# Stick-breaking attention: the mask moved into the scan, evictions shared anew, whole loads for keys and queries, and projection stores issued by ScalarE

### Which function is being tuned?

```python
def sb_block(q_blk, q_start, k, v, bias):
    # A[t,s] = sigmoid(z_ts) * prod_{s<j<t} (1 - sigmoid(z_tj)), strictly causal
    qb, s_len = q_blk.shape[1], k.shape[1]
    q_pos = q_start + jnp.arange(qb)
    valid = jnp.arange(s_len)[None, :] < q_pos[:, None]
    z = jnp.einsum('bqhd,bkhd->bhqk', q_blk, k) + bias[None, :, None, None]
    lneg = jnp.where(valid, jax.nn.log_sigmoid(-z), 0.0)
    suffix = lax.cumsum(lneg, axis=3, reverse=True) - lneg
    w = jnp.where(valid, jnp.exp(jax.nn.log_sigmoid(z) + suffix), 0.0)
    return jnp.einsum('bhqk,bkhd->bqhd', w, v)
...
kv = rmsnorm(h, g_kv) @ w_kv
proj = rmsnorm(h, g_norm_b[i]) @ w_in_b[i]
o = sb_attention(q, keys, vals, b_sb[i], pos0).reshape(Bn, T, SB_WIDTH) * jax.nn.silu(gate)
h = h + o.astype(h.dtype) @ w_out_b[i]
```

### Which lines change?

The mask: the constant `diag_mask` and its product go; a PSUM row `begin` holds zeros and, in its last 128 columns, an identity in 16-bit words, and the scan adds it, so that its product begins at the diagonal. Of every four evictions of the second head one goes to ScalarE, behind the first head's. The parts of keys and queries are stored in the order in which attention reads them, so that a pair's keys come in one load and a query group's in four contiguous ones; the first loads of attention, cut into 128 and 384 columns before, become whole. The turns of the first pair's keys and values stand two beats apart, and values wait for their own turn alone. The stores of both projections are issued by ScalarE and not by GpSimd. Beside this, two activation tables are loaded ahead, and one early load in the linear attention is issued later.

```diff
-    c.diag_mask = c.scope.sb("diag_mask", [P, P], BF16)
...
@@ project: scalar, after a block's evictions (gpsimd's store block goes; likewise in normalise_project)
+                if kind == "gate":
+                    act.wait_ge(gate_made, no * n_spans + n_spans)
+                else:
+                    act.wait_ge(copied, n * n_spans + n_spans)
+                act.wait_ge(gain_in, 16 * len(jobs))
+                _, _, _, dst, row = jobs[j]
+                act.dma_start(dst[ds(jb * P + row, P), :], out[:, b, :]).then_inc(stored[b], 16)
+                if kind == "parts":
+                    act.wait_ge(high_made, no * n_spans + n_spans)
+                    act.wait_ge(low_made, no * n_spans + n_spans)
+                    to = parts[j].rearrange("a u e p h n -> e h p (a u) n")
+                    for part, made in enumerate((high, low)):
+                        for h in range(2):
+                            act.dma_start(to[part, h, :, ds(jb * NCH, NCH), :],
+                                          made(0, SEQ).bitcast(F32)[h * HD:(h + 1) * HD, :].rearrange("p (u n) -> p u n", n=BANK)
+                                          ).then_inc(parts_stored, 16)
...
-            put(7 + m if pair == 0 else 40 * (pair - 1) + LAG + 1 + 2 * m, ("turn", pair, m))
+            put(6 + 2 * m if pair == 0 else 40 * (pair - 1) + LAG + 1 + 2 * m, ("turn", pair, m))
...
-        k2 = s.sb("k2", [P, 2, 2, SEQ])
+        k2 = s.sb("k2", [P, 2, NCH, 2, BANK])
...
+        o_ps, begin_words = s.ps("o_acc", [P, BANK]), s.ps("begin", [P, BANK])
+        begin = begin_words[:, :].bitcast(BF16)
...
+        def both_on_scalar(n):
+
+            return n % 4 == 3
...
             def load_k(pair):
-                for u in range(NCH):
-                    load_k_span(pair, u, 0, 4, in_k[pair % 2])
+                sp.dma_start(k2[:, pair % 2, :, :, :], k_parts[pair].rearrange("u e p h n -> (e p) u (h n)")
+                             ).then_inc(in_k[pair % 2], 16)
+            def load_first_k(u):
+                sp.dma_start(k2[:, 0, u, :, :], k_parts[0, u].rearrange("e p h n -> (e p) (h n)")).then_inc(in_first_k[u], 16)
             def load_q(pair, g):
                 for part, dst in enumerate((q_hi, q_lo)):
                     for half in range(2):
-                        sp.dma_start(dst[half * HD:(half + 1) * HD, g, :, :],
-                                     head_rows(part, q_parts + pair * P)[:, :, g * BANK:(g + 1) * BANK]
-                                     ).then_inc(in_q[g], 16)
+                        sp.dma_start(dst[half * HD:(half + 1) * HD, g, :, :], q_parts[pair, g, part]).then_inc(in_q[g], 16)
...
-            load_first_q(0, 0, 1)
-            load_first_k(0, 0, 1)
+            load_q(0, 0)
+            load_first_k(0)
             sp.dma_start(bias[:, 0, :], b_sb.unsqueeze(0).broadcast_to([P, NH])).then_inc(bias_in, 16)
-            load_first_q(2, 0, 1)
-            load_first_k(2, 0, 1)
-            load_first_q(0, 1, 4)
-            load_first_k(0, 1, 4)
-            load_first_q(2, 1, 4)
-            load_first_k(2, 1, 4)
+            load_q(0, 2)
+            load_first_k(2)
...
@@ tensor
-                if j == 4 * g + 3:
-                    pe.wait_ge(copied[1], turn_end[pair])
+                if j % 4 == 3:
+                    pe.wait_ge(copied[1], ring_no["turn", pair, j // 4] + 1)
...
-                if not carried:
-                    pe.matmul(z_ps[:, n % 2, size - P:size], c.ident_bf[:, :], c.diag_mask[:, :], start=True,
-                              stop=False, skip_group_check=True)
...
+            pe.wait_ge(begin_cleared, 1)
+            pe.transpose(begin[:, 1024 - P:1024], c.ident_bf[:, :], c.ident_bf[:, :]).then_inc(begin_made, 1)
...
@@ scalar
                     act.activation(wT[:, 0, n % 2, lo:BANK], wT_ps[:, 0, lo:BANK], ACT.Copy).then_inc(copied[0], 1)
+                    if both_on_scalar(n):
+                        act.wait_ge(turned[1], ring_no[(kind, pair, *x)] + 1)
+                        act.activation(wT[:, 1, n % 2, lo:BANK], wT_ps[:, 1, lo:BANK], ACT.Copy).then_inc(copied[1], 1)
...
@@ vector
+                if both_on_scalar(n):
+                    return
...
-                    dve.tensor_tensor_scan(passing, passing, zero[:, 0:1].broadcast_to([P, size]),
-                                           carry_of(t, h) if carried else rest[:, n % n_rest, 1024:1025],
-                                           ALU.mult, ALU.add).then_inc(scanned, 1)
+                        dve.tensor_tensor_scan(passing, passing, begin[:, 0:1].broadcast_to([P, size]),
+                                               carry_of(t, h), ALU.mult, ALU.add).then_inc(scanned, 1)
+                    else:
+                        dve.tensor_tensor_scan(passing, passing, begin[:, 1024 - size:1024][:, ::-1],
+                                               rest[:, n % n_rest, 1024:1025], ALU.mult, ALU.add).then_inc(scanned, 1)
...
@@ trunk
-    parts_b = [nc.dram_tensor(n, (2 * D, SEQ), F32).ap() for n in ("kq_hi", "kq_lo")]
+    k_parts = nc.dram_tensor("k_parts", (PAIRS, NCH, 2, HD, 2, BANK), F32).ap()
+    q_parts = nc.dram_tensor("q_parts", (PAIRS, NCH, 2, HD, 2, BANK), F32).ap()
+    parts_b = k_parts, q_parts
```

More of the change, by code:

```diff
@@ L115, in _ @@
         def _(pool):
-            for t in (c.ident, c.ident_bf, c.diag_mask):
+            for t in (c.ident, c.ident_bf):
                 pool.memset(t[:, :], 0.0).then_inc(zeroed, 1)
-            pool.wait_ge(zeroed, 3)
+            pool.wait_ge(zeroed, 2)
             for t in (c.ident, c.ident_bf):
@@ L207, in parts @@
                                    ACT.Copy).then_inc(x_hi_made, 1)
+            act.preload_act_table_set("sqrt_and_others")
             act.wait_ge(eps_set, 1)
@@ L231, in evict @@
                                    ACT.Sigmoid if gate else ACT.Copy).then_inc(copied, 1)
+                if gate:
+                    act.wait_ge(gate_made, (n - first_gate) * n_spans + n_spans)
+                else:
+                    act.wait_ge(copied, n * n_spans + n_spans)
+                act.wait_ge(gain_in, 32)
+                act.dma_start(dst[ds(n * P, width), :], out[0:width, b, :]).then_inc(stored[b], 16)
             evict(0, 0, 0, P, False, False)
             over_blocks(act, evict)
+            act.wait_ge(stored[0], 16 * (blocks // 2 + 1))
+            act.wait_ge(stored[1], 16 * (blocks // 2))
         @block.vector
@@ L324, in _ @@
             over_blocks(pe, step)
[L326 to L338, removed]
 def project(nc, c, name, xnT, jobs, parts, early):
@@ L420, in step @@
                         if q == 0 and from_tile(no, 1):
-                            act.wait_ge(parts_stored, no * 32)
+                            act.wait_ge(parts_stored, no * 64)
                         act.activation(high(at, size), acc[:, q, 0:size], ACT.Copy).then_inc(high_made, 1)
+                if kind == "gate":
+                    act.wait_ge(gate_made, no * n_spans + n_spans)
+                else:
+                    act.wait_ge(copied, n * n_spans + n_spans)
+                act.wait_ge(gain_in, 16 * len(jobs))
[10 more added lines that the diff above has]
+                                          ).then_inc(parts_stored, 16)
             over_blocks(act, step)
+            act.wait_ge(stored[0], 16 * (n_blocks // 2))
+            act.wait_ge(stored[1], 16 * (n_blocks // 2))
+            act.wait_ge(parts_stored, 64 * n_parts)
         @block.vector
@@ L495, in _ @@
             over_blocks(pe, step)
[L497 to L515, removed]
 def gla(nc, c, projT, w_alpha2, b_alpha, state_in, state_prompt, state_sample, o_out, sums, early):
@@ L658, in _ @@
             span(0, 3)
-            early.load(sp)
             sp.wait_ge(logit_cp, 5)
             gate_weights(1)
+            early.load(sp)
             def run(h, is_last):
@@ L1383, in prompt_attention @@
     k_rows, v_rows, g_rows = 0, D, 3 * D
-    k_parts, q_parts = 0, D
+    k_parts, q_parts = parts
     order = attention_schedule()
@@ L1434, in prompt_attention @@
         wT_ps = s.ps("wT_acc", [P, 2, BANK])
-        o_ps, zero = s.ps("o_acc", [P, BANK]), s.ps("zero", [P, BANK])
-        bias_in, setup = s.sem("bias_in"), s.sem("setup")
+        o_ps, begin_words = s.ps("o_acc", [P, BANK]), s.ps("begin", [P, BANK])
+        begin = begin_words[:, :].bitcast(BF16)
+        bias_in, setup, begin_cleared, begin_made = (s.sem(n) for n in ("bias_in", "setup", "begin_cleared", "begin_made"))
         in_k, in_q, in_raw_k, in_raw_v, in_g = s.sems("in_k", 2), s.sems("in_q", NCH), s.sems("in_raw_k", 2), s.sems("in_raw_v", 2), \
             s.sems("in_g", 2)
-        in_first_k, in_first_q = ({(u, lo): s.sem(f"{name}{u}_{lo}") for u, lo in pieces} for name, pieces in (
-            ("in_first_k", ((0, 0), (0, 1), (1, 0), (2, 0), (2, 1), (3, 0))), ("in_first_q", ((0, 0), (0, 1), (2, 0), (2, 1)))))
+        in_first_k = s.sems("in_first_k", NCH)
```

(71 more changed lines are left out.)

2 lines of the change are left out of this document (removed).

### What does the profiler show before the change?

The page is one execution under the profiler, slowest core; times in us unless marked ns, Lnnn a source line. Parts: engine busy times, 40 slices in busy tenths (PEclk is TensorE's granted clock), DMA queues, the critical chain, the costliest instruction groups (busy, mean ns, idle before and its releaser), DMA issues. The chain is left out here.

```text
span 3366.5 us, 49760 instructions
## 1 busy us (share of the span) xinstructions
PE 3155.3 (94%) x17836; PEld 2474.9 (74%) x17836; DVE 1661.5 (49%) x1967; ACT 1399.5 (42%) x2332; POOL 889.0 (26%) x936
## 2 busy tenths in 40 slices
PE   6999999799799799999999499999999999799998
PEld 6999999556588699999999355555555555466665
DVE  5111122387544411222222388998899897443442
ACT  5111111265311211112211278888888787344442
POOL 0000000254111000000000266776677675100000
PEclk8999999799899899999999699999999999899999
DMA  4122111455255421444431555343433410999995
GB/s 152 62 71 76 69 57 58 159 187 182 103 183 178 147 76 51 176 170 147 165 101 57 137 151 142 79 123 107 119 88 103 123 36 16 354 325 374 366 339 210
DMA packets 257393, 489.74 MB, mean 145 GB/s; under 512 B 27133, under 2 KB 142562, under 8 KB 245922
## 3 DMA queue, kind: packets, MB, share of 16 engines
q1 hardware_dynamic: 232450, 350.61, 32.3%
q0 software_dynamic: 24752, 136.63, 11.3%
HBM read 329.58 MB, written 157.59 MB: 145 GB/s over the span
## 5 line engine op out<-in xcount | busy, mean ns | idle before, releaser
L1736 POOL TENSOR_TENSOR att_w<-att_w,att_rest 128x1023 f32<-128x1023 f32 (+7 forms) x384 | 615.4, 1606 | 303.0 <-DVE att_rest L1703 289.9
L470 PE MATMUL projb_acc<-projb_x_hi,projb_w_hi 128*128 128x416 f32 x1280 | 451.0, 352 | 16.5 <-DVE projb_w_lo L452 16.5
L470 PE MATMUL projb_acc<-projb_x_hi,projb_w_lo 128*128 128x416 f32 x1280 | 449.2, 351 | 0.0
L470 PE MATMUL projb_acc<-projb_x_lo,projb_w_hi 128*128 128x416 f32 x1280 | 448.9, 351 | 0.0
L1564 PEld LDWEIGHTS att_wT_acc<-const_ident,att_w 128*128 128x128 f32 x2176 | 236.9, 142 | 210.2 <-issue 152.9
L1653 ACT ACTIVATE att_rest<-att_z,att_bias 128x1024 f32<-128x1024 f32 (+7 forms) x384 | 333.3, 868 | 85.4 <-PE att_z L1610 55.5
L1703 DVE TENSOR_TENSOR_SCAN att_rest<-att_rest,att_zero 128x128 f32<-128x128 f32 (+7 forms) x256 | 355.0, 1402 | 23.2 <-ACT att_rest L1653 23.1
L292 PE MATMUL proja_acc<-proja_x_hi,proja_w_hi 128*128 128x416 f32 x1000 | 353.7, 354 | 0.8 <-DVE proja_x_lo L265 0.7
L292 PE MATMUL proja_acc<-proja_x_hi,proja_w_lo 128*128 128x416 f32 x1000 | 351.8, 352 | 0.0
L292 PE MATMUL proja_acc<-proja_x_lo,proja_w_hi 128*128 128x416 f32 x1000 | 350.0, 350 | 0.0
L1564 PE MATMUL att_wT_acc<-const_ident,att_w 128*128 128x128 f32 x2176 | 314.9, 281 | 31.2 <-ACT att_k_tok L1668 14.8
(11 more groups left out here) (256 smaller groups left out, 4910.4 us busy)
## 6 DMA issues: line engine op xcount, KB each, us to landing
smp_k_pages<-in_cache_k SPq DMA_DIRECT2D x128, 512.0 KB, 7.2
smp_v_pages<-in_cache_v SPq DMA_DIRECT2D x128, 512.0 KB, 7.2
proj_b<-projb_out POOLq DMA_DIRECT2D x32, 1040.0 KB, 4.4
proj_a<-proja_out POOLq DMA_DIRECT2D x24, 1040.0 KB, 4.5
kq_hi<-early_area POOLq DMA_DIRECT2D x16, 1024.0 KB, 6.0
kq_lo<-early_area POOLq DMA_DIRECT2D x16, 1024.0 KB, 8.9
att_q_hi<-kq_hi SPq DMA_DIRECT2D x60, 256.0 KB, 4.1
att_q_lo<-kq_lo SPq DMA_DIRECT2D x60, 256.0 KB, 5.1
```

Of the source, the lines that this page charges most:

```text
L470: mm = pe.matmul(acc[:, q, 0:size], w[:, b, k, :], x[:, k, at:at + size], start=(k == 0 and w is w_hi and x is x_hi), stop=(k == KD - 1 an ...
L1736: pool.tensor_tensor(these, these, passed[:, 1:size], ALU.mult).then_inc(w_made, 1)
```

### What were the times without the change?

| what | value |
|---|---|
| time before | 3365.58 us |
| profiled execution | 3368.11 us, its span 3366.5 us |
| granted TensorE clock, mean | 0.969 |
| busy: PE, DVE, ACT, POOL | 3155.3, 1661.5, 1399.5, 889.0 us |
| scans with a carry (L1703) | 128, 299.3 us, 2338 ns each |
| scans without (L1703) | 256, 355.0 us, 1402 ns each |
| evictions of the second head (L1691, VectorE) | 320, 192.8 us, 602 ns each |
| evictions of the first head (L1676, ScalarE) | 320, 170.5 us, 533 ns each |
| sigmoids (L1653 and L1661, ScalarE) | 384 each, 333.3 and 332.2 us |

### What did the forecast say?

It took VectorE to pace the steady attention, ScalarE close behind and the limit after the change. About 28 us from attention's evictions, 12 from its start and 2 from stores made 42 us off: 3324 us, range 3285 to 3356.

### What happened to the run time?

New time over old: 0.9843, so faster.

The changed kernel takes 3314.2 us (median of four runs, 3310.51 to 3317.3) against 3365.75 us: the ratio is 0.9843, with a 95% interval of 0.9826 to 0.986. The forecast was 3324 us, with a range of 3285 to 3356. The profiled execution's span went from 3366.5 to 3313.6 us, 52.9 us less.

The account below looks back on a forecast made before the run.

Parts of the forecast that it names:

- two of the smaller terms: Outside the steady attention: 12 us net from loads and turns at its start, 2 us from the projections' stores.
- The moved evictions: Prompt attention: 80 of 320 evictions leave VectorE for ScalarE, 26 us less in the steady part, some 28 over the stage.
- The mask products: Prompt attention: 256 products, 57.7 us of overlapped records, leave TensorE, keeping it from being the next limit; nothing more counted.
- ScalarE as the new limit: Steady attention: VectorE falls to about 703 us busy, ScalarE rises to about 722 and limits; at 91% busy, 794 us.
- The scan kept its price: Attention's scan on VectorE: expected to cost the same when it reads its addend from a PSUM row.
- the prediction's rival: 256 uncarried scans reading a full PSUM row cost 20% more on 355 us: 71 us, about 3395 us; slower 0.06.
- The start of attention: Whole, contiguous loads bring the first tile some 3 us later, but fewer issues and spread turns: 12 us net gain.
- The ends of the projections: Stores on ScalarE's queue lie under projections that TensorE fills; a few microseconds at their ends, 2 us in the sum.

### Why was the prediction right, and where its steps were wrong?

The prediction named 3324 us and the kernel took 3314.2, inside its range. That the total came out so close is luck: two errors of the steady part cancelled, two of the smaller terms missed on opposite sides, and a stage that was not in the sum gave some 6 us.

The main cause: in the prompt attention's steady part, which fell from 901.7 to 872.3 us, two parts of the change paid about equally: the mask products taken off TensorE in the phases with causal tiles, and the 80 evictions moved from VectorE to ScalarE in the phases with full tiles. With the mask products alone put back on TensorE the kernel took 3331.05 us, 16.9 more than the changed one. With the moved evictions alone put back on VectorE it took 3328.21 us, 14.0 more. With both back it took 3341.57 us, 27.4 more, and the steady part took 901.7 us again.

1. The moved evictions. The prediction gave the whole steady gain, 28 us, to the 80 evictions taken from VectorE, by dividing ScalarE's new busy time by the share of 91% that the busiest engine had. The 28 us were near the sum (29.4 measured) and wrong as a term. The evictions are worth 14.2 us of the steady part on top of the rest of the change, and 12.9 us by themselves (901.7 less 888.8). They pay in the phases with full, carried tiles, where VectorE was busy for 22.12 of 22.16 us: those went from 22.16 to 21.22 and from 25.24 to 24.65 us per pair. In the causal phases, with the mask products still there, they paid nothing (45.72 to 45.70 and 23.59 to 23.68 us), though VectorE had less to do. With the mask products gone they paid 0.50 us in the longer causal stretch (44.67 to 44.17) and cost 0.19 in the shorter (22.91 to 23.10). The prediction had also taken the mean of all shapes for a moved eviction, 0.60 and 0.53 us; all 80 are full ones, 0.69 us on VectorE and 0.61 on ScalarE.

2. The mask products. The prediction took TensorE's relief for a safeguard and counted nothing for it. This step failed most: the 256 products are worth 15.2 us by themselves (901.7 less 886.5) and 16.5 on top of the rest. VectorE does not pace the causal tiles: it was busy for 40.95 of 45.72 us in the longer stretch, and less work for it changed nothing there. TensorE shows 44.90 us busy in that stretch, and ScalarE and VectorE waited 4.6 and 4.4 us in it for weights that TensorE turned. Without the products the two causal stretches went to 44.67 and 22.91 us. What paces the shorter one is shown less well: TensorE shows 22.50 of its 23.59 us and no other engine over 18.80, but the moved evictions changed it too. A product cost about 64 ns (15.2 us over the 238 that lie in the steady part), not its 226 ns record, most of which overlaps its neighbours.

3. ScalarE as the new limit. The prediction had VectorE fall below it. It did not become the limit. In the full tiles of the phase called rest VectorE still shows 21.02 of 21.22 us after the change, ScalarE 20.34. Over the whole steady part VectorE's busy time fell from 809.2 to 764.0 us and ScalarE's rose to only 763.3, from 742.7, about half of what was counted. The average over the steady part hid this: one share of 91% stood for stretches of about 100% and of 80 to 90%, and the gain has to be summed by stretch.

4. The scan kept its price, as expected. It reads a row of 16-bit words in PSUM as addend where it read one repeated word: the carried scan of 1024 took 2338 ns and takes 2335, all 256 causal scans took 355.0 us and take 353.5. The 71 us of the prediction's rival, a scan 20% dearer, did not come. At 2335 ns for 1024 elements it is at 2.28 ns each; the copy of 512 columns takes 686 ns, 1.34 ns each. The Trainium skill, "DVE: opcode table, instruction layouts, handler registers and perf-mode slots", section "Datapath and trigger behaviour", says that the built-in scan routes its result back to an earlier stage and so runs at half throughput. The trace agrees in direction: the scan's price per element is 1.7 times the copy's, and it does not move with its addend.

5. The start of attention. For whole, contiguous loads and turns spread out the prediction took 12 us net; the traces show 4.9. The first tile came 2.6 us later after the first load, near the 3 us that it allowed, and the stretch from there to the first pair's middle phase fell from 76.5 to 69.0 us. The loads' gain was over-sized, and a cost was left out. With the moved evictions and the mask products put back, the time from the first load to the middle phase is 74.9 us, against 82.3 before and 77.4 in the changed kernel. So loads and turns gave about 7.4 us, and the moved evictions, of which the prediction counted no cost here, took some 2.5 back. No run separates the whole loads from the spread turns.

6. The ends of the projections. For stores issued by ScalarE and not by GpSimd the prediction took 2 us, and the traces show 9.7: 3.7 and 6.0 at the two handovers to the next stage. With the stores issued by GpSimd again the kernel took 3322.03 us, 7.8 more than the changed one, and the two gaps grew by 3.0 and 3.4 us. The stores lie under TensorE's work only up to the last one, and the next stage waits for that to land and then for one more instruction of the engine that issued it, a DRAIN ahead of the barrier that closes the stage. The landing itself is the smaller part. The Trainium skill, "DMA: Bandwidth & Descriptors", section "Specifications", puts first-byte latency at about 1 us for a transfer issued by GpSimd and about 0.6 us for one issued by the sync or scalar queue. The traces agree in direction: the last stores landed 0.20 and 0.26 us later with GpSimd (2.79 for 2.59 and 4.17 for 3.91 us after their issue). The larger part is GpSimd's drain after the landing, which the prediction did not have: 2.10 and 2.67 us in that run, 2.10 and 5.28 us in the kernel before. With ScalarE issuing, its drain takes 0.01 us at both handovers. What shortened the second drain from 5.28 to 2.67 us, with GpSimd still issuing, is open.

7. The linear attention was not in the sum at all, and its stage is 6.1 us shorter, 5.3 of them in its first 75 us. With the early loads of the output weights put back ahead of the gate weights the kernel took 3316.74 us, 2.5 more, which the intervals do not tell from nothing; that first part of the stage took 72.8 us, where the changed kernel takes 69.7 and the kernel before 75.0. So 3.1 us have this cause, and the rest of the stage's gain has none that was shown.

### What carries over to other kernels?

Cut a pipelined stage by its phases before asking what bounds it: one engine that is busy for 90% on average may be the limit in some of the phases and have room in the others, and then two changes to two engines can both pay. Here their gains added up to within 1.3 us (14.2 and 16.5 against 29.4). A small product accumulated into a larger one is not free, though its record overlaps its neighbours: here it cost about 64 ns in each causal tile. A mask can ride in an operand that another engine reads anyway. At both handovers here the last store of a stage was on the path whatever the stage's bound, and so was the drain of the engine that waited for it; read both in the trace before choosing the issuer.

### What did the runs show of the hardware that was not expected?

ScalarE's sigmoids of 1024 columns have longer records in every run in which ScalarE also takes the second head's evictions: 1147 and 1151 ns in the changed kernel, 1140 and 1146 ns with the mask products back, against 1121 and 1115 ns with the evictions back on VectorE, 1118 and 1114 with both back, and 1117 and 1113 before. Nothing in their shape changed, and no run here tells why. A longer record is not as much more busy time, though. Over the steady part the sum of ScalarE's records rose from 812.8 to 882.5 us, but its busy time only from 742.7 to 763.3 us: the records overlap their neighbours more.

GpSimd's DRAIN instruction at the end of a projection is on the path where GpSimd issued the last store: it ran for 2.1 to 5.3 us after that store had landed, while ScalarE's took 0.01 us. Its length was not the same each time: at the end of projection b it took 5.28 us in the kernel before and 2.67 us in the changed kernel with the stores given back to GpSimd.
